# Wider products in the chunk inverses, and filler products ahead of two waits, in a two-block mixer network

## What was changed

On every level the two products of a head now stream all 128 columns of Q and of Z, both into the whole of bank `b0`, and DVE reads the 64 columns that it wants from there. Two products of a matrix of ones by itself, whose result nobody reads, stand before the wait of each level after the first (into `b1`), and eight before the wait for the state in chunks 1 to 3 (into bank 3).

```diff
--- before.py
+++ after.py
@@ -530,6 +530,11 @@
                     m = pe.transpose(bank[5][:, b * P:(b + 1) * P], PJ[:, 5, 2 + b * P:2 + (b + 1) * P], ident)
                 m.then_inc(PE.sem, PE.tick("vnat", l))
 
+        def keep_busy(b, n):
+
+            for _ in range(n):
+                pe.matmul(bank[b][:, 0:P], ones[:], ones[:], start=True, stop=True)
+
 
         def attention(l, kv):
             b0 = 4 + 2 * kv
@@ -599,10 +604,11 @@
             yield
             yield
             for lv in range(1, RW_LEVELS):
-                w = 1 << lv
+                if lv > 1:
+                    keep_busy(b1, 2)
                 pe.wait_ge(DVE.sem, DVE.at("inv_q", l, c, lv - 1))
                 for h in range(MH):
-                    x = pe.matmul(bank[b0][:, h * HD:(h + 1) * HD], L[:, h, :], half(Q, w, 1)[:, h], start=True, stop=True)
+                    x = pe.matmul(bank[b0][:, h * P:(h + 1) * P], L[:, h, :], Q[:, h, :], start=True, stop=True)
                 x.then_inc(PE.sem, PE.tick("inv_z", l, c, lv))
                 for h in range(MH):
                     x = pe.transpose(bank[b1][:, h * P:(h + 1) * P], Q[:, h, :], ident)
@@ -611,8 +617,7 @@
                 pe.wait_ge(DVE.sem, DVE.at("inv_z", l, c, lv))
                 pe.wait_ge(ACT.sem, ACT.at("inv_t", l, c, lv))
                 for h in range(MH):
-                    x = pe.matmul(bank[b0][:, 256 + h * HD:256 + (h + 1) * HD], Tm[:, h, :], half(Z, w, 1)[:, h],
-                                  start=True, stop=True)
+                    x = pe.matmul(bank[b0][:, h * P:(h + 1) * P], Tm[:, h, :], Z[:, h, :], start=True, stop=True)
                 x.then_inc(PE.sem, PE.tick("inv_q", l, c, lv))
                 yield
                 yield
@@ -655,6 +660,7 @@
                 return rw_nat[:, c % 2, j, h // 2, 64 * (h % 2):64 * (h % 2) + 64]
             pe.wait_ge(DVE.sem, DVE.at("rw_m", l, c, 2))
             if c:
+                keep_busy(3, 8)
                 pe.wait_ge(DVE.sem, DVE.at("rw_x", l, c - 1))
                 pe.wait_ge(ACT.sem, ACT.at("rw_y", l, c - 1))
 
@@ -1837,7 +1843,6 @@
             L, Z = rw_inv[c % 2][:, 0], rw_inv[c % 2][:, 2]
             Q = rw_Q[c // 2][:, c % 2]
             b0 = 2 * (c % 2)
-            zs, qs = (bank[b0][:, o:o + 256].rearrange("p (h n) -> p h n", h=MH) for o in (0, 256))
             yield
             v.wait_ge(PE.sem, PE.at("inv_a", l, c))
             for x in range(2):
@@ -1857,12 +1862,12 @@
                 mask = k_("levels")[:, (lv - 1) * HD:lv * HD].unsqueeze(1).broadcast_to([P, MH, HD])
                 v.wait_ge(PE.sem, PE.at("inv_z", l, c, lv))
                 v.wait_ge(DVE.sem, DVE.at("inv_clear", l, c, lv - 1))
-                v.tensor_tensor(half(Z, w, 1), blocks(zs, w), blocks(mask, w), ALU.mult).then_inc(
+                v.tensor_tensor(half(Z, w, 1), half(hb(b0), w, 1), blocks(mask, w), ALU.mult).then_inc(
                     DVE.sem, DVE.tick("inv_z", l, c, lv))
                 yield
                 last = lv == RW_LEVELS - 1
                 v.wait_ge(PE.sem, PE.at("inv_q", l, c, lv))
-                v.tensor_tensor(half(Q, w, 1), half(Q, w, 1), blocks(qs, w), ALU.add).then_inc(
+                v.tensor_tensor(half(Q, w, 1), half(Q, w, 1), half(hb(b0), w, 1), ALU.add).then_inc(
                     DVE.sem, DVE.tick(*(("inverses", l, c) if last else ("inv_q", l, c, lv))))
                 if not last:
```

## What the kernel has to compute

```python
def step(S, inp):
    r_t, w_t, k_t, v_t, kk_t, a_t = inp
    s_kk = jnp.einsum('bhvk,bhk->bhv', S, kk_t)
    S = (S * w_t[:, :, None, :] - s_kk[..., None] * (kk_t * a_t)[:, :, None, :]
         + v_t[..., None] * k_t[:, :, None, :])
    return S, jnp.einsum('bhvk,bhk->bhv', S, r_t)
_, y = lax.scan(step, S0, xs)
```

## The kernel as it stood

| | us |
|---|---|
| measured time, median of 3 runs | 4269.18 (4267.51 to 4273.25) |
| profiled execution | 4272.93 |
| its span | 4271.6 |
| PE busy | 3823.4 (90%) |
| PE weight loads busy | 3133.2 (73%) |
| DVE busy | 2337.2 (55%) |
| ACT busy | 1454.1 (34%) |

### Profiler output for the unedited kernel

One profiled execution on the slowest core, in us unless ns is written; L12 is line 12 of the kernel. 1 busy time (PEld: TensorE's weight loads), 2 busy tenths in 40 slices (PEclk: granted clock), 3 DMA queues, 4 the chain that ended last, 5 costly groups with the idle time before them and its releaser, 6 DMA issues.

```text
span 4271.6 us, 45239 instructions
## 1 busy us (share of the span) xinstructions
PE 3823.4 (90%) x18292; PEld 3133.2 (73%) x18292; DVE 2337.2 (55%) x3907; ACT 1454.1 (34%) x2261; POOL 86.0 (2%) x124
## 2 busy tenths in 40 slices
PE   5999988899999999888999896678999979667998
PEld 3888777688878877776888784466888858455886
DVE  5666554477765665534785674446333366445434
ACT  3322452332242234414222423535122252344222
POOL 0000000000000000000000000000000000000000
PEclk8999986799999999768999997888999989888999
DMA  6665210255646643003563221011222212102332
GB/s 219 197 193 158 79 30 1 64 182 183 194 148 195 191 132 88 17 1 104 177 196 114 59 61 40 1 40 40 65 65 62 63 45 78 41 13 67 97 95 84
DMA packets 570831, 414.12 MB, mean 97 GB/s; under 512 B 10848, under 2 KB 535392, under 8 KB 569856
## 3 DMA queue, kind: packets, MB, share of 16 engines
q1 hardware_dynamic: 531680, 269.52, 21.7%
q0 software_dynamic: 32640, 125.84, 8.8%
q10 hardware_dynamic: 6304, 15.89, 1.0%
HBM read 407.95 MB, written 2.10 MB: 96 GB/s over the span
## 4 chain that ended last, share of the span: by engine, by line
PE 83%; DVE 8%; ACT 6%; DMA 2%; issue 1%; ACTq 0%; DVEq 0%
PE bank L450 24%; PE bank L451 24%; PE bank L452 23%; PE bank L883 1%; PE bank L614 1%; PE bank L605 1%; PE bank L856 1%; ACT L953 1%; PE bank L798 1%; ACT L955 1%; DVE OUT L1969 1%; DVE XC L1971 1%; PE bank L608 1%; DVE ada_dump L1542 1%; PE bank L643 1%
## 5 line engine op out<-in xcount | busy, mean ns | idle before, releaser
L450 PE MATMUL bank<-H1H,WH 128*128 128x512 f32 x1856 | 744.1, 401 | 80.4 <-DVE H1L L1593 43.8
L1524 DVE TENSOR_TENSOR WL<-stage,WH 128x1024 fp32r<-128x1024 f32 (+1 forms) x518 | 623.3, 1204 | 259.0 <-ACT WH L946 257.9
L451 PE MATMUL bank<-H1L,WH 128*128 128x512 f32 x1856 | 731.1, 394 | 0.0
L452 PE MATMUL bank<-H1H,WL 128*128 128x512 f32 x1856 | 730.6, 394 | 0.0
L946 ACT CAST WH<-stage 128x1024 fp32r<-128x1024 f32 (+1 forms) x518 | 534.8, 1033 | 552.7 <-DMA stage<-in_w_mlp 250.5
L450 PE MATMUL bank<-HH,WH 128*128 128x512 f32 (+1 forms) x1584 | 568.1, 359 | 42.5 <-DVE HL L1593 26.8
L451 PE MATMUL bank<-HL,WH 128*128 128x512 f32 (+1 forms) x1584 | 563.8, 356 | 0.0
L452 PE MATMUL bank<-HH,WL 128*128 128x512 f32 (+1 forms) x1584 | 562.4, 355 | 0.0
L451 PE MATMUL bank<-GL,WH 128*128 128x512 f32 (+1 forms) x1472 | 545.9, 371 | 0.0
L450 PE MATMUL bank<-GH,WH 128*128 128x512 f32 (+1 forms) x1472 | 545.7, 371 | 0.0
L452 PE MATMUL bank<-GH,WL 128*128 128x512 f32 (+1 forms) x1472 | 545.5, 371 | 0.0
(11 more groups left out here) (369 smaller groups left out, 3883.1 us busy)
## 6 DMA issues: line engine op xcount, KB each, us to landing
ada_w<-in_w_ada POOLq DMA_DIRECT2D x120, 1024.0 KB, 5.5
stage<-in_w_ffn_in SPq DMA_DIRECT2D x176, 512.0 KB, 3.8
stage<-in_w_mlp SPq DMA_DIRECT2D x128, 512.0 KB, 4.0
stage<-in_w_ffn_out SPq DMA_DIRECT2D x64, 512.0 KB, 3.9
stage<-in_w_in SPq DMA_DIRECT2D x46, 512.0 KB, 3.6
stage<-in_w_mix_in SPq DMA_DIRECT2D x40, 512.0 KB, 3.7
stage<-in_w_ffn_out SPq DMA_DIRECT2D x32, 384.0 KB, 3.3
stage<-in_w_mix_out SPq DMA_DIRECT2D x16, 512.0 KB, 5.4
```

Source lines behind the costliest of these rows:

```text
L450: pe.matmul(out, WH[:, s, k, :], hi[:, k, t0:t0 + nt], start=first and k == ks[0], stop=False)
L451: pe.matmul(out, WH[:, s, k, :], lo[:, k, t0:t0 + nt], start=False, stop=False)
L452: m = pe.matmul(out, WL[:, s, k, :], hi[:, k, t0:t0 + nt], start=False, stop=last and k == ks[-1])
L1524: v.tensor_tensor(WL[:, s, 0:kt], stage[:, s, 0:kt], WH[:, s, 0:kt].bitcast(F32), ALU.subtract).then_inc(DVE.sem, DVE.tick("w_lo", u))
```

## Timing with the edit

The edit saved 1.1% of the run time.

The kernel with the change takes 4223.09 us (median of 4 runs, 4212.57 to 4223.74) against 4271.22 us for the kernel before (median of 4): a ratio of 0.9887, 95% interval 0.9867 to 0.9907, some 48 us less. The profiled execution of the changed kernel is its shortest one, 4212.57 us with a span of 4211.3 us; the other three are within 1 us of 4223.

The account below looks back on a forecast made before the run. The prediction took TensorE at a lowered clock, mostly loading weights, to bound the kernel where the change acts. 63 us back from the clock less about 23 us of unhidden fillers is 40 us, giving 4230 us, range 4185 to 4282.

Parts of the forecast that it names:

- TensorE bounds this stage, and it is slow because its clock is low, though it is hardly ever idle: In block 1's mixers in each layer, TensorE is 80 to 90% busy at a granted clock of only 0.6 to 0.8.
- Twice the columns cost next to nothing: In the widened products the weight load sets the pace, about 0.12 or 0.24 us a pass, hiding the added columns.
- The wider products raise the clock of both stages from a mean of 0.66 to 0.80, worth 63 us: Over the two stages, about 420 us with TensorE busy 360 us, twice the columns lift the clock, giving 63 us back.
- The fillers cost some 23 us that nothing hides: Unread products: forty pairs cost 20 to 39 us, the state's six mostly fall into waits; about 23 us stays unhidden.
- The strongest way to the other side: the columns don't suffice and the fillers come on top, 4295 us: The clock stays put and fillers add time at the half clock, about 4295 us; slower overall was given 0.22.
- the inverses' fillers only cost: Before levels after the first, with almost no wait to hide them, forty pairs of 0.5 to 1 us: 20 to 39 us.

## Afterwards

### Why the prediction was right, and which terms were mis-sized

The main cause: TensorE's clock. It was compared in two stretches of each layer, the inverses (from their first product to the end of the last level) and the state behind them (to the first product of the group norm), one profiled execution for each kernel. The kernel with the wide products alone, with not one instruction more than before, took 4234.44 us (ratio 0.9912), because the granted clock in the two stretches of the inverses went from 0.68 and 0.73 to 0.93, and those stretches from 283.6 to 241.3 us. The eight unread products before each wait for the state, added alone to the kernel before, gave another part: 4253.63 us (ratio 0.9957), the state's stretches 136.7 us instead of 148.8 us. The third part, the two unread products ahead of the later levels, worked against the change: without them the kernel took 4212.55 us (ratio 0.9855, 0.9836 to 0.9873) instead of 4223.09 us (0.9887, 0.9867 to 0.9907). The two intervals overlap by a little; the traces tell them apart, with inverses of 249.7 us with these products and 242.5 us without. A second pair of kernels, without the eight unread products, says the same: 248.5 and 241.3 us.

Point by point, the prediction was 4230 us, from 40 us net, and the time is 4223 us, 48 us less than before:

- *TensorE bounds this stage, and it is slow because its clock is low, though it is hardly ever idle.* Right. In the kernel before there is a stretch of 20 us with TensorE busy for 18.99 us and a clock of 0.50, its 1.2 GHz level. The prediction has the inverses nearly alone there, which is not so: 37 of the 101 passes are the attention's. With the change DVE's and ACT's busy times are the same to within 1 us and the stage is 52.1 us shorter. The Trainium skill ("TensorE: Matmul & The Clock Gate", Part 1, "What's actually happening") puts it so: "the default state is throttled, and activity releases the throttle". The trace agrees as far as it goes: the clock stood at 0.50 in that stretch, and over the inverses it rose to 0.93 when their products streamed more. It adds that the busy time alone doesn't tell whether the clock will rise.
- *Twice the columns cost next to nothing.* Nearly right. Eight passes of 128 columns take 1.06 us and eight of 64 took 1.00 us, at the full clock in both cases, and their eight weight loads 0.97 us in both: the load nearly sets the pace. The prediction put the difference at nothing; over the 96 groups of eight passes it comes to some 6 us (an estimate, 96 x 0.06 us). DVE, which now reads every other block out of a bank, is busy for 76.8 us in the first layer's inverses with the wide products alone (77.1 us before).
- *The wider products raise the clock of both stages from a mean of 0.66 to 0.80, worth 63 us.* Right for the inverses, wrong for the state. The sum took the busy time of both, though no product of the state was widened: with the wide products alone the state's stretches kept 147.9 us (148.8 us before) and a clock of 0.63. The state's gain came from the eight unread products, which the prediction had under the costs, mostly hidden in a wait. With the wide products and these, and without the third part, the four stretches took 374.7 us instead of 432.4 us: 57.7 us, near the 63 us, but from two sources where the prediction had one. That the sum came so near is luck in part. Inside it, two sizes were off against each other. The rise was larger: weighted by their lengths, the four stretches went from 0.68 to 0.90 with the whole change, which by the prediction's own formula would be 366 us x (1 - 0.68/0.90) = 90 us. But what TensorE gains isn't all gained at the end. With the wide products alone its busy time in the inverses fell by 55 us (245.5 to 190.3 us), and its idle time there rose by 13 us (38.1 to 51.0 us): a faster TensorE waits more for DVE and ACT. Nearly all of it stands before the second products of a level, which need DVE's mask and ACT's copies (16.2 us of waiting before, 28.9 us after). The stretches became 42 us shorter.
- *The fillers cost some 23 us that nothing hides.* Too large. Fillers are the unread products. The state's fill 2.05 us of a wait of 3.19 us in four of six places and outlast a shorter wait by some 1 us in the other two; with the whole change they cost some 2 us by this, and gain clock. The inverses' forty pairs are 0.44 us each, 18 us in all, and lengthen their stretches by only 7 us (241.3 to 248.5 us beside the wide products, 242.5 to 249.7 us with the state's fillers as well): TensorE's busy time rises by 12.7 us, as the clock goes from 0.93 to 0.95, and 5.5 us of waiting go away. So the net of 40 us came from a gain that was a little too large (63 us against 57.7 us) and a cost that was much too large (23 us against some 7 us), and the errors partly cancelled.
- *The strongest way to the other side: the columns don't suffice and the fillers come on top, 4295 us.* Didn't happen. The columns did suffice in the inverses (0.93), and even with the narrow products both kinds of filler together gave 4237.16 us (ratio 0.9916): the inverses ran at 0.88 and 0.87 and took 259.6 us.

That the inverses' fillers only cost, as the prediction had it, did not hold in general. They raise the clock where it is low: with narrow products, adding them to the state's fillers took the kernel from 4253.63 to 4237.16 us. They cost time where another part of the change has already raised it.

What stays open: by what rule more columns raise the clock, since the runs show only that it rises; why the eight unread products, added alone, shortened the whole time by some 18 us when the state's stretches became only 12.1 us shorter; why the state's clock differs between the layers, which run the same instructions (0.85 and 0.73 with the whole change, 0.71 and 0.85 without the inverses' fillers), and the 8 us outside of the stage in the one profiled execution, which is the shortest of four.

### What to carry to other kernels

Where TensorE is busy and its granted clock still low, look at what it is busy with: products with few columns behind full weight loads. Widening them, where the load sets the pace anyway, cost here 0.06 us for eight passes and brought some 38 us (ratio 0.9912). Count its gain only where products are widened. Unread products did best in waits that were already there, and each kind is to be tried alone, since one that helped beside narrow products (16 us) cost 7 us beside wide ones. Price such a change by the stretch's length, not by TensorE's busy time, since what the clock gives back became waiting in part (13 us of 55 us).

### What the runs showed of the hardware that was not expected

- A busy TensorE at the half clock: in the first layer's last state step it was busy for 9.15 us of 10 (740 to 750 us) at 0.50, with the whole change, too.
- The pace of loading f32 weights followed the clock: eight passes of 64 columns in 1.00 us at the full and in 1.94 us at the half, their eight weight loads in 0.97 us and 1.78 us.
- At a low clock the same instructions vary: inverses that no part of the change touched took 283.6 us in one profiled execution and 271.0 us in another, while with wide products, at 0.93 or more, two kernels that share the inverses' code agree within 1.2 us in the sum of both layers (241.3 and 242.5 us, 248.5 and 249.7 us) and within 2.0 us in a single one (121.0 and 123.0 us).
